# Input projections of two FFNs as seven half-width block products by Strassen's scheme

### What does this kernel compute?

```python
def adaln(x, mod, k):
    return rms_norm(x) * (1 + mod[:, :, k + 1]) + mod[:, :, k]
def swiglu(h, w_in, w_out):
    g, u = jnp.split(h @ w_in, 2, axis=-1)
    return (jax.nn.silu(g) * u) @ w_out
...
    for i in range(DEPTH):
...
        h = h + 0.5 * mod[:, :, 2] * swiglu(adaln(h, mod, 0), ffn_in[i, 0], ffn_out[i, 0])
        if ctx_needed:
            hc = hc + 0.5 * modc[:, :, 2] * swiglu(adaln(hc, modc, 0), ffn_in[i, 0], ffn_out[i, 0])
...
        h = h + mod[:, :, 5] * y.astype(h.dtype)
        h = h + 0.5 * mod[:, :, 8] * swiglu(adaln(h, mod, 6), ffn_in[i, 1], ffn_out[i, 1])
        if ctx_out:
            hc = hc + modc[:, :, 5] * yc.astype(hc.dtype)
            hc = hc + 0.5 * modc[:, :, 8] * swiglu(adaln(hc, modc, 6), ffn_in[i, 1], ffn_out[i, 1])
    return rms_norm(h) * final_norm_w
```

### Which lines change?

For the FFNs "01" and "10" the input projection of one gate tile and its value tile is taken as a two-by-two block product: two tiles by two halves of the input features, times two halves of the input features by two streams. It is done with seven products of 256 columns in place of eight (lines 1, 2, 5, 6, 3, 7, 4), each over four blocks of 128 features and three matmuls. Four of the seven left operands are sums of weight quarters, made by GpSimd (`fast_sum`); each of the seven is split by ScalarE and VectorE (`fast_hi`, `fast_lo`). The right operands and their differences are made once at the start of each FFN. The seven results are added up by VectorE and GpSimd, GpSimd also multiplies gate and value, and all 22 tiles of the product are split into high and low at the end of the input projection (`g_split`, `g_low`) in place of one by one. Ten slots hold split weights, three buffers raw ones. FFN "00" takes 20 loads of `ada` weights in place of 10, "01" and "10" take 5 each. The output projections keep their matmuls. Parts of the diff that only allocate buffers and semaphores, or order the loads, are left out.

```diff
--- before.py
+++ after.py
@@ -28,10 +28,26 @@
 CW = 2048
 MODT = 9 * DT
 FIRST_M = 2 * DT
-IN_LOADS = 10
+IN_LOADS = {"00": 20, "01": 5, "10": 5}
 OUT_LOADS = 8
 HY_LOADS = 6
 XB_LOADS = 4
+FAST = {"01": 0, "10": 1}
+LINES = (1, 2, 5, 6, 3, 7, 4)
+STEPS = [(0, 1), (1, 1), (0, 2), (1, 2), (0, 5), (1, 5), (0, 6), (1, 6), (0, 3), (1, 3), (0, 7), (1, 7),
+         (2, 1), (0, 4), (2, 2), (1, 4), (2, 5)]
+for _m in range(2, FT - 1):
+    STEPS += [(_m, 6), (_m + 1, 1), (_m, 3), (_m + 1, 2), (_m, 7), (_m + 1, 5), (_m, 4)]
+STEPS += [(FT - 1, 6), (FT - 1, 3), (FT - 1, 7), (FT - 1, 4)]
+NS = len(STEPS)
+AT = {s: q for q, s in enumerate(STEPS)}
+SUMMED = (5, 6, 3, 7)
+SUM_N = {s: n for n, s in enumerate([s for s in STEPS if s[1] in SUMMED])}
+SLOTS = {"01": (8, 9, 0, 1, 4, 5, 2, 3, 6, 7), "10": (8, 9, 2, 3, 6, 7, 0, 1, 4, 5)}
+SWAP = {"01": 1, "10": 0}
+QUARTER = {1: 0, 2: 1, 4: 3}
...
+        xc = at("xc", [P, 7, 2, 4, L], F32R, o_xh)
+        xs_out = at("xs_out", [P, DT, NT], F32, o_xh + 40 * KB)
+        xs_of = {"hy": xs, "01": xs_out, "10": xs_out, "mb": xs_out}
+        xf = at("xf", [P, DT, NT], F32, big + 52 * KB)
+        xd = at("xd", [P, 4, 4, L], F32, big + 68 * KB)
+        gs = at("gs", [P, FT, NT], F32, big + 44 * KB)
+        gsh = [at(f"gsh{k}", [P, NT], F32R, o_xh + 2 * (k if k < 20 else k + 16) * KB) for k in range(FT)]
         ksb = at("ksb", [P, 4, 5, 512], F32, big)
         hyu = at("hyu", [P, 24, NT], F32, big + 40 * KB)
...
+        raw3 = [at("raw_third", [P, CW], F32, big + 32 * KB)] + raw
...
+        o_slot = [o_w + 4 * i * KB for i in range(8)] + [big + 24 * KB, big + 28 * KB]
+        wslot = [at(f"wslot{i}", [P, 2, 512], F32R, o) for i, o in enumerate(o_slot)]
+        wsum = [at(f"wsum{i}", [P, 512], F32, o + 2 * KB) for i, o in enumerate(o_slot)]
...
+            def fast_load(key, m, view):
+                for s in range(2):
+                    sp.dma_start(raw3[m % 3][:, 1024 * s:1024 * s + 1024].rearrange("p (k n) -> p k n", n=P),
+                                 view[:, :, s * FFN + m * P:s * FFN + m * P + P]).then_inc(raw3_in[m % 3], 16)
+            def raw3_free(key, m):
+                sp.wait_ge(n_lo, NS * FAST[key] + AT[m, 4] + 1)
+                sp.wait_ge(n_sum, 4 * FT * FAST[key] + SUM_N[m, 7] + 1)
...
+            def fast_hi(key, q):
+                f, (m, p) = FAST[key], STEPS[q]
+                slot = SLOTS[key][q % 10]
+                if p in SUMMED:
+                    act.wait_ge(n_sum, 4 * FT * f + SUM_N[m, p] + 1)
+                    x = wsum[slot][:]
+                else:
+                    act.wait_ge(raw3_in[m % 3], 32 * (f * (8 if m % 3 == 0 else 7) + m // 3 + 1))
+                    if q >= 10:
+                        act.wait_ge(n_used, NS * f + q - 9)
+                    elif q >= 2:
+                        act.wait_ge(w_used, ffn_in[key].w - (1 if q < 6 else 0))
+                    elif key == "01":
+                        act.wait_ge(cm_mul, 32)
+                    else:
+                        act.wait_ge(ada_av, 2 * ada_out_ffn["01"].end)
+                    x = raw3[m % 3][:, 512 * QUARTER[p]:512 * QUARTER[p] + 512]
+                act.activation(wslot[slot][:, 0, :], x, ACT.Copy).then_inc(n_hi, 1)
+            def fast_x_hi(key, layer, k0, line):
+                f = FAST[key]
+                for k in range(4):
+                    t = DT * k0 + k
+                    if line == 1:
+                        act.wait_ge(x_rms, 8 * f + k + 1)
+                        x, b = xf[:, k, 0:L], mods[layer][:, t, 0:1]
+                    elif line == 2:
+                        act.wait_ge(x_rms, 8 * f + 5 + k // 2)
+                        x, b = xf[:, 4 + k, 0:L], mods[layer][:, t + 4, 0:1]
+                    elif line == 3:
+                        act.wait_ge(x_rms, 8 * f + 8)
+                        x, b = xf[:, 4 + k, L:NT], mods[layer][:, t + 4, 1:2]
+                    else:
+                        n = SUMMED.index(line) if line in (5, 6) else 2 if line == 7 else 3
+                        act.wait_ge(x_diff, 4 * f + n + 1)
+                        x, b = xd[:, n, k, :], dmod[:, n, k:k + 1]
+                    act.activation(xc[:, LINES.index(line), 0, k, :], x, ACT.Identity, bias=b).then_inc(x_hi, 1)
+            def take(key, m, p):
+                f = FAST[key]
+                act.wait_ge(n_used, NS * f + AT[m, p] + 1)
+                if m >= 2 and p == 1:
+                    act.wait_ge(took[4], FT * f + m - 1)
+                    act.wait_ge(c22, FT * f + m - 1)
+                elif m >= 2:
+                    act.wait_ge(g_ctx, FT * f + m - 1)
+                act.activation(kept(m, 1 if p == 1 else 3), region(m, p), ACT.Copy).then_inc(took[p], 1)
...
+            def g_split(key, k):
+                f = FAST[key]
+                act.wait_ge(g_lat, FT * f + k + 1)
+                act.wait_ge(g_ctx, FT * f + k + 1)
+                if k < 20:
+                    act.wait_ge(n_used, last_use(key, LINES[k // 4]))
+                else:
+                    act.wait_ge(ada_av, 2 * ada_in_ffn[key].end)
+                act.activation(gsh[k][:], gs[:, k, :], ACT.Copy).then_inc(g_hi, 1)
+            def fast_ffn(key, layer, k0, ahead):
+                f, po, sw = FAST[key], ffn_out[key], SWAP[key]
+                root(key)
+                fast_hi(key, 4)
+                fast_hi(key, 5)
+                for line in (1, 2):
+                    fast_x_hi(key, layer, k0, line)
+                fast_hi(key, 6)
+                fast_x_hi(key, layer, k0, 5)
+                split = 0
+                for q in range(NS):
+                    if q + 7 < NS:
+                        fast_hi(key, q + 7)
+                    if q in (0, 2, 4, 6):
+                        fast_x_hi(key, layer, k0, LINES[3 + q // 2])
+                    m, p = STEPS[q]
+                    if p in (1, 5):
+                        take(key, m, p)
+                    if q >= 2 and STEPS[q - 2][1] in (2, 3):
+                        m, p = STEPS[q - 2]
+                        act.wait_ge(took[p], FT * f + m + 1)
+                        x = gs[:, m, 0:L] if p == 2 else gs[:, m, L:NT]
+                        act.activation(x, x, ACT.Silu).then_inc(silu1 if p == 2 else silu2, 1)
+                    if q >= NS - 6:
+                        for k in (split, split + 1):
+                            g_split(key, k)
+                        split += 2
+                    if q == NS - 3:
+                        act.wait_ge(n_used, NS * f + NS - 4)
+                        split_hi(po.w + sw, OUT_COLS, po.raw % 2, po.raw // 2 + 1, None)
+                for k in range(split, FT):
+                    if k == split + 4:
+                        act.wait_ge(n_used, NS * f + NS)
+                        split_hi(po.w + 1 + sw, OUT_COLS, (po.raw + 1) % 2, (po.raw + 1) // 2 + 1, None)
+                    g_split(key, k)
+                act.activation(rs[:, 8:9], eps[:], ACT.Sqrt)
...
+            def fast_lo(key, q):
+                f, (m, p) = FAST[key], STEPS[q]
+                slot = SLOTS[key][q % 10]
+                if p in (5, 6):
+                    dve.wait_ge(n_sum, 4 * FT * f + SUM_N[m, {5: 6, 6: 3}[p]] + 1)
+                dve.wait_ge(n_hi, NS * f + q + 1)
+                x = wsum[slot][:] if p in SUMMED else raw3[m % 3][:, 512 * QUARTER[p]:512 * QUARTER[p] + 512]
+                dve.tensor_tensor(wslot[slot][:, 1, :], x, wslot[slot][:, 0, :].bitcast(F32), ALU.subtract).then_inc(n_lo, 1)
...
+            def fast_x_lo(key, layer, k0, line, k):
+                t = DT * k0 + k
+                if line == 1:
+                    x, b = xf[:, k, 0:L], mods[layer][:, t, 0:1]
+                elif line == 2:
+                    x, b = xf[:, 4 + k, 0:L], mods[layer][:, t + 4, 0:1]
+                elif line == 3:
+                    x, b = xf[:, 4 + k, L:NT], mods[layer][:, t + 4, 1:2]
+                else:
+                    n = SUMMED.index(line) if line in (5, 6) else 2 if line == 7 else 3
+                    x, b = xd[:, n, k, :], dmod[:, n, k:k + 1]
+                n = LINES.index(line)
+                dve.wait_ge(x_hi, 28 * FAST[key] + 4 * n + k + 1)
+                dve.scalar_tensor_tensor(xc[:, n, 1, k, :], x, b, xc[:, n, 0, k, :].bitcast(F32),
+                                         ALU.add, ALU.subtract).then_inc(x_lo, 1)
+            def fast_norm(key, layer, k0):
+                invert_rms(norms[key], NT)
+                dve.wait_ge(rms_bc, norms[key].norm + 1)
+                def scaled(k0_, k1, tok):
+                    dve.wait_ge(xs_done, SCALED[key] * DT + k1)
+                    dve.tensor_tensor(xf[:, k0_:k1, tok], xs_out[:, k0_:k1, tok],
+                                      bank[7][:, tok].unsqueeze(1).to_broadcast([P, k1 - k0_, L]), ALU.mult).then_inc(x_rms, 1)
+                lat, ctx_ = slice(0, L), slice(L, NT)
+                scaled(0, 1, lat)
+                for k in range(1, 4):
```

(245 more changed lines are left out.)

139 lines of the change are left out of this document (101 added, 38 removed).

### What does the profiler show before the change?

How to read it: one execution, slowest core, us unless ns; L and a number is a source line. 1 busy time by engine, 2 the same in 40 slices (tenths; PEclk the granted TensorE clock), 3 DMA queues, 4 the chain that set the end, 5 groups by cost and what they waited for, 6 DMA issues and landing times. The chain is left out here.

```text
span 2022.9 us, 24420 instructions
## 1 busy us (share of the span) xinstructions
PE 1954.5 (97%) x9876; PEld 1632.6 (81%) x9876; DVE 1296.3 (64%) x1799; ACT 714.4 (35%) x1006; POOL 219.3 (11%) x156
## 2 busy tenths in 40 slices
PE   7999999999999999999999999999999997889998
PEld 4788888878888788888887888888788994588888
DVE  5755646777888375554677555477775669846654
ACT  4522222232212332222324222232444536635542
POOL 1000000100074300000110000011000013530001
PEclk9999999999999999999999999999999999999999
DMA  9544436553440254443555445265443536754554
GB/s 362 201 148 146 145 92 192 155 165 103 157 152 14 76 182 157 142 139 110 182 156 177 146 130 161 71 195 172 135 158 93 162 116 169 186 167 160 185 159 144
DMA packets 279302, 306.46 MB, mean 151 GB/s; under 512 B 9459, under 2 KB 249748, under 8 KB 277398
## 3 DMA queue, kind: packets, MB, share of 16 engines
q1 hardware_dynamic: 275398, 293.57, 46.2%
q10 hardware_dynamic: 3792, 11.33, 1.5%
HBM read 298.44 MB, written 6.43 MB: 151 GB/s over the span
## 5 line engine op out<-in xcount | busy, mean ns | idle before, releaser
L1716 PE MATMUL banks<-xhl,wh 128*128 128x512 f32 (+1 forms) x1756 | 668.4, 381 | 13.9 <-DVE xhl L1106 7.8
L1717 PE MATMUL banks<-xhl,wh 128*128 128x512 f32 (+1 forms) x1756 | 665.6, 379 | 0.0
L1718 PE MATMUL banks<-xhl,wl 128*128 128x512 f32 (+1 forms) x1756 | 665.2, 379 | 0.0
L1026 DVE TENSOR_TENSOR wl<-raw,wh 128x2048 fp32r<-128x2048 f32 (+1 forms) x194 | 401.5, 2069 | 240.8 <-ACT wh L610 235.8
L610 ACT ACTIVATE wh<-raw 128x2048 fp32r<-128x2048 f32 (+1 forms) x200 | 347.9, 1739 | 540.7 <-PE banks L1718 467.2
L1716 PEld LDWEIGHTS banks<-xhl,wh 128*128 128x128 f32 x1756 | 334.3, 190 | 78.3 <-issue 10.6
L1718 PEld LDWEIGHTS banks<-xhl,wl 128*128 128x128 f32 x1756 | 334.2, 190 | 61.5
L1717 PEld LDWEIGHTS banks<-xhl,wh 128*128 128x128 f32 x1756 | 334.4, 190 | 59.8
L1716 PE MATMUL banks<-gh,wh 128*128 128x512 f32 (+1 forms) x704 | 255.5, 363 | 1.9 <-DVE wl L1026 1.9
L1717 PE MATMUL banks<-gl,wh 128*128 128x512 f32 (+1 forms) x704 | 255.2, 363 | 0.0
L1718 PE MATMUL banks<-gh,wl 128*128 128x512 f32 (+1 forms) x704 | 255.2, 362 | 0.0
(11 more groups left out here) (275 smaller groups left out, 2052.0 us busy)
## 6 DMA issues: line engine op xcount, KB each, us to landing
raw<-in_ffn_in SPq DMA_DIRECT2D x88, 1024.0 KB, 5.1
raw<-in_ffn_out SPq DMA_DIRECT2D x64, 704.0 KB, 4.9
ada_rawf<-in_ada_rest SPq DMA_DIRECT2D x60, 512.0 KB, 4.0
ada_rawo<-in_ada_rest SPq DMA_DIRECT2D x48, 512.0 KB, 4.1
raw<-in_mb_in_w SPq DMA_DIRECT2D x24, 1024.0 KB, 5.4
raw<-in_hy_in_w SPq DMA_DIRECT2D x12, 1024.0 KB, 5.3
afb<-decays SPq DMA_DIRECT2D x32, 256.0 KB, 3.8
raw<-in_mb_out_w SPq DMA_DIRECT2D x8, 1024.0 KB, 6.1
```

The costliest lines, as they stand in the source:

```text
L1026: dve.tensor_tensor(wl[n_slot][:, 0:cols], raw[r_slot][:, 0:cols], wh[n_slot][:, 0:cols].bitcast(F32), ALU.subtract).then_inc(w_lo, 1)
L1716: pe.matmul(dst, h, x_hi, start=start, stop=False)
L1717: pe.matmul(dst, h, x_lo, start=False, stop=False)
L1718: return pe.matmul(dst, l_, x_hi, start=False, stop=stop)
```

### How long did it take before?

| what | value |
|---|---|
| time, median of 3 runs | 2017.4 us (2016.12 to 2021.39) |
| profiled execution, its own time | 2024.7 us |
| its span | 2022.9 us |
| mean granted TensorE clock | 0.988 |
| PE busy | 1954.5 us, 97% |
| PEld busy | 1632.6 us, 81% |
| DVE busy | 1296.3 us, 64% |
| ACT busy | 714.4 us, 35% |
| POOL busy | 219.3 us, 11% |
| HBM | 306.46 MB, mean 151 GB/s |

### What was predicted before the run?

VectorE's and GpSimd's summed work on SBUF pairs, 13.2 us a pair of tiles, was to replace TensorE's 10.8 us as the bound. 2017 + 106 (44 pairs) + 20 (edges) gave about 2143 us, range 2080 to 2215.

### What happened to the run time?

The edit cost 7.1% of the run time.

The changed kernel took 2161.35 us (median of four, 2157.73 to 2165.08) where the one before took 2017.39 us: a ratio of 1.071, 95% interval 1.0686 to 1.0734. It is 144 us slower. The profiled execution has a span of 2163.3 us against 2022.9 us.

A forecast was written before the change was run, and what follows sets the result against it.

The forecast's parts named there:

- two engines' work has to be added up: Input projections' body: GpSimd 7.7 us and VectorE 4.8 plus 1.3 us on SBUF pairs queue, 13.8, taken as 13.2 us a pair.
- The size of that term: Input projections of "01" and "10": 13.2 us against TensorE's 10.8 us, 2.4 us more a pair, 106 us over 44 pairs.
- GpSimd's 256-column operations: Input projections' body: four a pair, estimated at half of a 512-column weight sum's 1.28 us.
- That PSUM reads run beside GpSimd: Input projections' body: VectorE's additions from PSUM assumed to run beside GpSimd, so left out of the 13.8 us sum.
- The edges: Right operands, their four differences and the split of 22 product tiles cost 10 us more in each FFN, 20 us.
- The doubled modulation work in the first FFN: FFN "00": the doubled modulation work fits in VectorE's idle time, with no time added.
- The way to the other side: Engines interleave with little waiting, TensorE stays the bound: 2017 - 30, 1987 us; chance of faster by over 0.3% 0.10.
- GpSimd's speed or the chain through four engines: Input projections' body: with low parts read from PSUM, distance stays over 12 us, time over 2145 us; no chance given.
- VectorE alone: Input projections' body: with weight sums left out, distance stays over 12 us, time over 2145 us; no chance given.
- TensorE's fallen clock: Start and end of each projection: clock after idle time costs; low parts from PSUM leave over 2130 us; no chance given.

### Why was the prediction right, and which of its terms were off?

**The main cause.** VectorE and GpSimd exclude each other while both read pairs of SBUF operands: of 230 subtractions for the left operands' low parts that VectorE began while a GpSimd operation was running, 229 ended only 0.55 us after it. This change puts eight such GpSimd operations and seven such VectorE operations into every pair of tiles, and TensorE waits for them. With the subtractions' first operand in a PSUM bank, same engine, length and count, the kernel took 2060.78 us in place of 2161.35 us; with the low parts of right operands and product tiles moved as well, 2033.29 us. So 128 of the 144 us hang on that operand. (The operand's values changed with its place, not the work.) What is left over the kernel before, 17 us, is the net of a gain in the body and larger losses at the edges and in the first FFN.

**The step that decided: two engines' work has to be added up.** The prediction took GpSimd's and VectorE's SBUF-pair work as one queue, 13.8 us a pair of tiles, eased to 13.2, against TensorE's 10.8 us before the change. It held in kind: VectorE's 512-column subtraction, 0.68 us alone, averaged 1.06 to 1.36 us, and GpSimd's 512-column addition, 1.28 us alone, 1.6 to 1.8 us. The Trainium skill, page "SBUF — State Buffer", section "Who interferes with whom", says that a VectorE instruction with two SBUF inputs contends with a GpSimd instruction that reads SBUF, and that the second to issue blocks until the first is done; the trace agrees, as a VectorE subtraction begun at 859.99 us ended 0.56 us after GpSimd's addition, at 861.42 us.

**The size of that term was too large.** Seven products took 12.7 us and not 13.2, and the kernel before took 11.0 us a pair over a whole projection (242.1/22) and not 10.8. For the 44 pairs that is 75 us over the kernel before (154 products at 1.81 us, 279 us, in place of 242 and 241 us), where 106 us were forecast; against the 10.1 us that TensorE alone needed for seven products once nothing blocked it, the lost gain included, it is 114 us. (Counted from TensorE's 16th to its 148th product the pace is 12.5 us, by which some 9 of these 75 us belong to the edges.) Part of it shows in the rows: a blocked subtraction ends 0.55 us after its blocker and not 0.68, 0.9 us a pair; the sum took full durations and a lump of 0.6 us off. GpSimd's 256-column operations went the other way: taken at 0.64 us, they last 0.71 us at the least. The rest stays open.

**That PSUM reads run beside GpSimd** was assumed, and right: VectorE's 256-column additions from PSUM took 0.41 us beside GpSimd at work. The same section of the Trainium skill's page "SBUF — State Buffer" says that a VectorE instruction with at most one SBUF input, outside the two-port modes, does not contend with GpSimd; the trace agrees: the 159 such additions that lie wholly within a GpSimd operation took 0.40 to 0.42 us.

**The edges were forecast at 20 us and cost about 64 us: the step that missed.** The forecast was 10 us in each FFN for the right operands, their differences and the split of the product tiles, as work on which the two engines collide. Contention is only about half of what start and end cost, and the output projections had no term. The parts:
- Start and end of the two input projections, 39 us (299.3 and 298.4 us less 279 us each). At the start 28 low parts meet four GpSimd differences of 1024 columns, each a pair of SBUF operands. Four low parts took 7.89 us together where four others took 1.66 us. TensorE's granted clock was 0.75 there, and 1.00 in the body once nothing was blocked. But TensorE's first fifteen products, 43.5 us in this kernel, still took 34.2 us with the low parts' operands in PSUM and the weight sums left out, where the body's rate gives 21.6 us: VectorE was busy for 33.15 of the first 36.8 us there. Between the last product and the first matmul of the output projection lay 10.1 us, and 3.8 us without the contention.
- Output projections and the step between the FFNs, 25 us. In each output projection TensorE waits 3.7 us for VectorE's low parts of the weights, and its first matmuls, behind a wait of 9.8 us, run at a low clock: granted 0.51 from 1012.1 to 1016.0 us in "01". Another 8.9 us are one wait at the end of "01" that was not looked for, and most of it has nothing to do with the two engines. VectorE and ScalarE take up the first weights of "10" ahead of the last residual of "01", in program order; those weights are only loaded once the last modulation piece is done:
```profile
1134.35 0.16 DVE L1447 TENSOR_TENSOR dmod<-mods,dmod 128x4 f32<-128x4 f32 x1
1140.10 1.19 DVE L1438 TENSOR_TENSOR wslot<-raw_third,wslot 128x512 fp32r<-128x512 f32 x1 [5.59 <-ACT wslot L843]
1143.66 1.27 DVE L1438 TENSOR_TENSOR wslot<-raw,wslot 128x512 fp32r<-128x512 f32 x1 [2.36 <-ACT wslot L843]
1144.85 1.74 DVE L1438 TENSOR_TENSOR wslot<-raw_third,wslot 128x512 fp32r<-128x512 f32 x1
1146.52 1.74 DVE L1438 TENSOR_TENSOR wslot<-raw,wslot 128x512 fp32r<-128x512 f32 x1
1148.18 0.86 DVE L1361 SCALAR_TENSOR_TENSOR hT<-banks,mods,hT 128x256 f32<-128x256 f32 x2
```
```profile
1139.37 0.63 ACT L843 ACTIVATE wslot<-raw_third 128x512 fp32r<-128x512 f32 x1 [12.09 <-DMA raw_third<-in_ffn_in]
```
  The last residual (L1361) stands behind four low parts that stand behind a DMA; TensorE, idle from 1140.2 us on, waits for 8.93 us. The four low parts take 5.9 us, again beside GpSimd's weight sums. With the weight sums left out, and the low parts' operands in PSUM from the ninth product on (these four are not among them), they took 2.8 us and the wait was still 6.5 us:
```profile
PE banks L2198 <- ACT tt L953: 6.5, 1, 6.5
```
  So about 2.4 us of this wait are contention, and 6.5 us program order and the load. That another order of these would win the time back was not tried.

The rows of the two groups of four low parts, VectorE at the start of "01":
```profile
725.69 7.89 DVE L1463 SCALAR_TENSOR_TENSOR xc<-xd,dmod,xc 128x256 fp32r<-128x256 f32 x4
...
734.71 1.66 DVE L1463 SCALAR_TENSOR_TENSOR xc<-xd,dmod,xc 128x256 fp32r<-128x256 f32 x4
```

**The doubled modulation work in the first FFN was to fit in idle time.** It did not quite: the first product of "01" comes 5.4 us later. In the input projection of "00" TensorE waits for VectorE's low parts of the weights, 4.4 us in two waits, where it waited for nothing before:
```profile
PE banks L2166 <- DVE wl L1253: 4.4, 2, 3.7
```

**The sum came out near because two misses met.** Forecast 106 + 20 + 0 = 126 us; measured 75 + 64 + 5, less 4 us behind the two FFNs, 140 us by the spans (the 4 us lie within what executions of one kernel differ by). 2143 us was forecast, 2161 us measured.

**The way to the other side** was that the two engines interleave freely and TensorE's gain of 30 us remains. When their contention was nearly taken away, seven products did take 10.1 us against 10.85 us (48 matmuls of 0.226 us), so the body's rate would be worth 242.1 - 22 x 10.1 = 20 us in each projection; but the whole projection took 239.4 us, as its first 15 products need 34.2 us and not the 21.6 us of that rate, and 3.8 us lie between its last product and the output projection. Even without contention and without the weight sums the kernel took 2029.09 us, ratio 1.0071 to the one before. By its trace and that of the kernel before, its two input projections were 7 us shorter, but the first product of "01" came 4.8 us later, the output projection of "01" with its residual took 9.0 us more, that of "10" 2.8 us more, and the step between the FFNs 1.0 us more. So contention turned a loss of about 13 us into one of 144 us; it did not turn a gain into a loss.

**Rivals.** That GpSimd's speed or the chain through four engines sets the pace falls: with the subtractions' operand moved, all the weight sums are still made, and the body runs at TensorE's rate, 188.04 of 188.30 us busy. That VectorE alone sets it falls as well: with the weight sums left out and VectorE's work kept the kernel took 2045.91 us. TensorE's fallen clock is a consequence for the most part: it is 1.00 in the body of all runs where the body has no waits.

### What carries over to other kernels?

When work is moved from TensorE to VectorE and GpSimd, add up the durations of those of their operations that read two SBUF operands, as if one engine did them all, and compare the sum with TensorE's time for the same piece; here about 12.7 us stood against 10.1. If one operand can come from PSUM, or one party's operations can be left out, the sum falls. An eighth fewer products must also pay for its own preparation: price the start, the end and every wait that program order puts ahead of the last residual, before the saving in the body.

### What did the runs show of the hardware?

Matmuls of 256 columns, each with its own 128x128 weight load, ran 187.7/1566, 0.120 us apart with nothing in their way. After a wait of 3.06 us they went at 0.215 us: the granted clock was 0.50 from 870.5 to 872.0 us, 1.2 GHz in place of 2.4 GHz. TensorE's rows (start us, us), before and behind that wait in the changed kernel:
```profile
866.18 0.28 PE L2319 MATMUL banks<-xc,wslot 128*128 128x256 f32 x1
866.30 0.28 PE L2320 MATMUL banks<-xc,wslot 128*128 128x256 f32 x1
...
870.75 0.41 PE L2320 MATMUL banks<-xc,wslot 128*128 128x256 f32 x1
870.97 0.41 PE L2321 MATMUL banks<-xc,wslot 128*128 128x256 f32 x1
```
So a late VectorE costs TensorE a little more than the wait itself. The mean clock of the profiled executions was 0.988 before, 0.962 after, and 0.980 with the low parts of left operands, right operands and product tiles read from PSUM; the forecast had no term for this.
